# An MLP by two halves of its inner width in place of four quarters, with fixed weight slots

### What does this kernel compute?

```python
D_MODEL, DEPTH, D_FF = 1024, 4, 4096

def squared_relu_mlp(h, w1, w2):
    return jnp.square(jax.nn.relu(h @ w1)) @ w2

for i in range(DEPTH):                       # mixer: diff. attention, neighbourhood, grouped-query, Hyena
    mod = jnp.split((silu(c) @ ada_w[i] + ada_b[i])[:, None, :], 6, axis=-1)
    ...
    x = layer_norm(DN_ALPHA * x + mod[2] * mixer(...), ln_g[i, 0], ln_b[i, 0])
    f = squared_relu_mlp(modulate(x, mod[3], mod[4]), mlp_w1[i], mlp_w2[i])
    x = layer_norm(DN_ALPHA * x + mod[5] * f, ln_g[i, 1], ln_b[i, 1])
```

### Which lines change?

The inner width is taken in two halves of four column chunks each. `uT` doubles to 16 chunks of 128, `ring2` shrinks from four slots to three. The down projection of a half accumulates two pieces of 1024 rows in one bank, so a tile's half row is gated and added twice per MLP. Each weight piece of a half has a fixed slot, and the pieces are issued in the order of `MLP_PIECES`. The transposes of the third token block come after two blocks of `h @ w1` in place of four. ScalarE squares only the first chunk's first two blocks in the first half. VectorE's layer norm affine of tiles 4 to 11 is spread over three places.

```diff
-    k.uT = sbuf(k, "uT", [128, 8, T], BF16)
+    k.uT = sbuf(k, "uT", [128, 16, T], BF16)
-    k.ring2 = sbuf(k, "ring2", [128, 4, 8, 512], BF16)
+    k.ring2 = sbuf(k, "ring2", [128, 3, 8, 512], BF16)
...
-MLP_SLOTS = (0, 1, 3, 2, 6, 4, 5)
...
-def mlp_order(i, fb):
-    if fb == 0:
-        order = [("u", 0, 0), ("u", 0, 1), ("ada", 0), ("u", 1, 0), ("u", 1, 1), ("tr",), ("u", 0, 2), ("u", 1, 2), ("ada", 1), ("ada", 2)]
-    else:
-        order = [("u", 0, 0), ("u", 0, 1), ("u", 0, 2), ("ada", 0), ("u", 1, 0), ("u", 1, 1), ("u", 1, 2), ("ada", 1), ("ada", 2)]
-    return [o for o in order if o[0] != "ada" or i < DEPTH - 1]
-
-
-def squared_by(k, fb, tb):
-    return k.act_did if fb == 0 and tb < 2 else k.vec_did
+def mlp_order(i, half):
+
+    order = [("u", 0, 0), ("u", 0, 1), ("tr",), ("u", 0, 2), ("u", 1, 0), ("ada", 0), ("u", 1, 1), ("u", 1, 2), ("ada", 1),
+             ("u", 2, 0), ("u", 2, 1), ("ada", 2), ("u", 2, 2), ("u", 3, 0), ("ada", 3), ("u", 3, 1), ("ada", 4), ("u", 3, 2), ("ada", 5)]
+    return [o for o in order if (o[0] != "ada" or i < DEPTH - 1) and (o[0] != "tr" or half == 0)]
+
+
+MLP_PIECES = (("u", 0, 0), ("u", 1, 1), ("ada", 0, 2), ("ada", 1, 0), ("u", 2, 2), ("u", 3, 0), ("ada", 2, 1),
+              ("down", (0, 0), 3), ("down", (1, 0), 4), ("down", (0, 1), 5), ("ada", 3, 1), ("ada", 4, 1), ("down", (1, 1), 2), ("ada", 5, 1))
+
+
+def mlp_weights(k, i, half, n):
+
+    w = {}
+    for what, which, slot in MLP_PIECES:
+        if what == "u":
+            w["u", which] = k.weights.take((slot,), ("mlp_w1", i, 0, 512 * (4 * half + which)), gate=n)
+        elif what == "down":
+            kq, hf = which
+            w["down", kq, hf] = k.weights.take((slot,), ("mlp_w2", i, half * 2048 + kq * 1024, hf * 512), gate=n)
+        elif i < DEPTH - 1:
+            w["ada", which] = k.weights.take((slot,), ("ada_w", i + 1, 0, 512 * (6 * half + which)), gate=n)
+    return w
+
+
+def squared_by(k, half, c, tb):
+    return k.act_did if half == 0 and c == 0 and tb < 2 else k.vec_did
...
         for t in range(NT):
-            for cc in range(2):
-                pe.wait_ge(*squared_by(k, fb, t // 4).at("u", i, 2 * fb + cc, t // 4, 3))
+            for c in range(4):
+                pe.wait_ge(*squared_by(k, half, c, t // 4).at("u", i, half, c, t // 4, 3))
             for hf in range(2):
-                pe_out(k, (hs, fb), t, hf, lambda kc, t=t: k.uT[:, kc, t * 128:(t + 1) * 128], ws[hf], ALL7)
+                key = (hs, half)
+                b = k.banks.take(ALL7, "o", key, t, hf)
+                pe.wait_ge(*free_bank(k, "o", key, t, hf))
+                for kq in range(2):
+                    slot = slot_view(k, w["down", kq, hf])
+                    pe.wait_ge(*landed(k, w["down", kq, hf]))
+                    for kc in range(8):
+                        m = pe.matmul(k.ps[:, b, :], lhsT=k.uT[:, kq * 8 + kc, t * 128:(t + 1) * 128], rhs=slot[:, kc, :],
+                                      start=(kq == 0 and kc == 0), stop=(kq == 1 and kc == 7))
+                m.then_inc(*k.pe_did.up("o", key, t, hf))
...
-            elif o[0] == "tr":
-                for t in (4, 6, 8, 10):
-                    vec_affine(k, hs_in, (t, t + 1))
...
+                if half == 0 and c > 0 and tb == 0:
+                    for t in ((4,), (6, 8), (10,))[c - 1]:
+                        vec_affine(k, hs_in, (t, t + 1))
```

More of the change, by code:

```diff
@@ L426, in o_key, with pe_ada @@
 def o_key(hs):
-    return (hs, 3) if hs % 2 == 0 else hs
-def pe_ada(k, i, j, slots, gate=None):
+    return (hs, 1) if hs % 2 == 0 else hs
+def pe_ada(k, i, j, w):
     pe = k.pe
-    w = k.weights.take(slots, ("ada_w", i, 0, 512 * j), gate=gate)
     slot = slot_view(k, w)
@@ L708, in pe_mlp @@
     last = i == DEPTH - 1
-    k.weights.turn[MLP_SLOTS] = 0
     if i == 1:
@@ L713, in pe_mlp @@
         k.pool_at.setdefault(w0 + 1, []).append(("tabs", (9, 10, 11, 12, 13, 14, 15)))
-    for fb in range(4):
-        w1 = {}
-        for o in mlp_order(i, fb):
+    for half in range(2):
+        w = mlp_weights(k, i, half, n)
+        for o in mlp_order(i, half):
             if o[0] == "ada":
-                pe_ada(k, i + 1, 3 * fb + o[1], MLP_SLOTS, n)
+                pe_ada(k, i + 1, 6 * half + o[1], w["ada", o[1]])
             elif o[0] == "tr":
@@ L722, in pe_mlp @@
             else:
[L723 to L728, removed]
+                c, tb = o[1:]
+                slot = slot_view(k, w["u", c])
+                pe.wait_ge(*landed(k, w["u", c]))
                 pe.wait_ge(*k.act_did.at("hT", hs_in, tb))
                 for mb in range(4):
-                    b = k.banks.take(ALL7, "u", i, c, tb, mb)
-                    pe.wait_ge(*free_bank(k, "u", i, c, tb, mb))
+                    b = k.banks.take(ALL7, "u", i, half, c, tb, mb)
+                    pe.wait_ge(*free_bank(k, "u", i, half, c, tb, mb))
                     for kc in range(8):
@@ L735, in pe_mlp @@
                                       rhs=k.hT[:, kc, tb * 512:(tb + 1) * 512], start=(kc == 0), stop=(kc == 7))
-                    m.then_inc(*k.pe_did.up("u", i, c, tb, mb))
+                    m.then_inc(*k.pe_did.up("u", i, half, c, tb, mb))
                 if tb == 2:
-                    k.pe_did.also("w", w1[cc])
-        ws = [k.weights.take(MLP_SLOTS, ("mlp_w2", i, fb * 1024, hf * 512), gate=n) for hf in range(2)]
+                    k.pe_did.also("w", w["u", c])
         for t in range(NT):
-            for cc in range(2):
-                pe.wait_ge(*squared_by(k, fb, t // 4).at("u", i, 2 * fb + cc, t // 4, 3))
+            for c in range(4):
+                pe.wait_ge(*squared_by(k, half, c, t // 4).at("u", i, half, c, t // 4, 3))
             for hf in range(2):
-                pe_out(k, (hs, fb), t, hf, lambda kc, t=t: k.uT[:, kc, t * 128:(t + 1) * 128], ws[hf], ALL7)
+                key = (hs, half)
[8 more added lines that the diff above has]
+                m.then_inc(*k.pe_did.up("o", key, t, hf))
                 if t == NT - 1:
-                    k.pe_did.also("w", ws[hf])
-            if fb == 3 and not last and t in (5, 9):
+                    for kq in range(2):
+                        k.pe_did.also("w", w["down", kq, hf])
+            if half == 1 and not last and t in (5, 9):
                 for cp in range(4):
                     pe_tr(k, hs, 0 if t == 5 else 1, cp, ALL7)
-        k.pe_did.also("mlp_o", i, fb)
+        k.pe_did.also("mlp_o", i, half)
     k.pe_did.also("phase", n)
@@ L766, in act_mlp @@
                 continue
-            cc, tb = o[1:]
-            c = 2 * fb + cc
-            mine = squared_by(k, fb, tb) is k.act_did
+            c, tb = o[1:]
+            mine = squared_by(k, half, c, tb) is k.act_did
             for mb in range(4):
-                b = k.banks.of("u", i, c, tb, mb)
-                act.wait_ge(*k.pe_did.at("u", i, c, tb, mb))
+                b = k.banks.of("u", i, half, c, tb, mb)
+                act.wait_ge(*k.pe_did.at("u", i, half, c, tb, mb))
                 if r >= 4:
@@ L775, in act_mlp @@
                 act.activation(k.r32[:, r % 4, :], k.ps[:, b, :], AF.Relu).then_inc(*k.act_did.up("r", i, r))
-                k.banks.leave(k.act_did, "u", i, c, tb, mb)
+                k.banks.leave(k.act_did, "u", i, half, c, tb, mb)
                 if mine and mb > 0:
-                    act_square(k, i, r - 1, c, tb, mb - 1)
-                k.r_free[r % 4] = squared_by(k, fb, tb).at("u", i, c, tb, mb)
+                    act_square(k, i, r - 1, half, c, tb, mb - 1)
+                k.r_free[r % 4] = squared_by(k, half, c, tb).at("u", i, half, c, tb, mb)
                 r += 1
             if mine:
-                act_square(k, i, r - 1, c, tb, 3)
-        if fb == 3:
+                act_square(k, i, r - 1, half, c, tb, 3)
+        if half == 1:
             for p in range(6):
@@ L791, in act_mlp, with act_square @@
                             act_hT(k, hs, p // 2, cp)
-def act_square(k, i, r, c, tb, mb):
+def act_square(k, i, r, half, c, tb, mb):
     act = k.act
     act.wait_ge(*k.act_did.at("r", i, r))
-    act.activation(k.uT[:, (c % 2) * 4 + mb, tb * 512:(tb + 1) * 512], k.r32[:, r % 4, :], AF.Square).then_inc(*k.act_did.up("u", i, c, tb, mb))
+    act.activation(k.uT[:, c * 4 + mb, tb * 512:(tb + 1) * 512], k.r32[:, r % 4, :], AF.Square).then_inc(*k.act_did.up("u", i, half, c, tb, mb))
 def vec_mlp(k, i, n):
@@ L804, in vec_mlp @@
     r = 0
-    for fb in range(4):
-        for o in mlp_order(i, fb):
+    for half in range(2):
+        for o in mlp_order(i, half):
             if o[0] == "ada":
-                vec_ada(k, i + 1, 3 * fb + o[1])
-            elif o[0] == "tr":
-                for t in (4, 6, 8, 10):
-                    vec_affine(k, hs_in, (t, t + 1))
-            else:
-                cc, tb = o[1:]
-                c = 2 * fb + cc
+                vec_ada(k, i + 1, 6 * half + o[1])
+            elif o[0] == "u":
+                c, tb = o[1:]
```

(27 more changed lines are left out.)

### Where does the old version spend its time?

How to read it: one execution, slowest core, us unless ns; L and a number is a source line. 1 busy time by engine, 2 the same in 40 slices (tenths; PEclk the granted TensorE clock), 3 DMA queues, 4 the chain that set the end, 5 groups by cost and what they waited for, 6 DMA issues and landing times.

```text
span 4382.1 us, 50882 instructions; the slowest of 8 cores (4321.2 to 4382.1 us)
## 1 busy us (share of the span) xinstructions
PE 3389.2 (77%) x17860; PEld 1530.6 (35%) x17860; DVE 2243.1 (51%) x3598; ACT 1289.7 (29%) x1996; POOL 242.9 (6%) x295
## 2 busy tenths in 40 slices
PE   1598747777999768779996677799955677777996
PEld 1133323443444323234443322244432333333442
DVE  0243055456456343564566754545676455545557
ACT  2333223554212313342114365421222200004111
POOL 1000100000000000000000000000011100000000
PEclk8566879888999879889998788899977788888998
DMA  9312822103753625437643310366244534336311
GB/s 178 96 51 64 156 47 39 30 11 49 116 92 53 116 36 92 73 55 113 90 73 62 49 20 10 64 101 97 40 84 86 105 106 106 96 101 106 49 29 58
DMA packets 258348, 328.64 MB, mean 75 GB/s; under 512 B 16178, under 2 KB 228691, under 8 KB 258100
## 3 DMA queue, kind: packets, MB, share of 16 engines
q0 software_dynamic: 211760, 254.72, 34.9%
q1 hardware_dynamic: 46340, 70.67, 5.3%
HBM read 507.12 MB, written 26.28 MB: 122 GB/s over the span
## 4 chain that ended last, share of the span: by engine, by line
PE 62%; DVE 13%; DMA 13%; issue 7%; ACT 5%; DVEq 0%; POOL 0%; SPq 0%; ACTq 0%; POOLq 0%
PE psall L560 17%; PE psall L734 15%; DVE rec L2292 4%; PE psall L1741 4%; PE psall L1181 3%; PE psall L1197 3%; PE psall L916 3%; PE psall L1834 3%; DMA ring<-ada_w 2%; PE psall L931 2%; PE psall L1893 2%; PE psall L1728 2%; DMA ring<-mlp_w 2%; PE psall L1875 2%; DMA ring<-hy_w_in 1%
## 5 line engine op out<-in xcount | busy, mean ns | idle before, releaser
L734 PE MATMUL psall<-hT,ring 128*128 128x512 bf16 x3072 | 687.9, 387 | 59.1 <-DMA ring<-mlp_w 36.0
L560 PE MATMUL psall<-ring,uT 128*128 128x512 bf16 x3072 | 670.5, 380 | 11.3 <-DVE x L853 11.3
L2062 ACT ACTIVATE PT<-psall 128x1024 bf16<-128x1024 f32 (+4 forms) x480 | 462.3, 1009 | 440.7 <-PE psall L1834 209.9
L775 ACT ACTIVATE r<-psall 128x512 f32<-128x512 f32 x384 | 229.1, 598 | 963.7 <-PE psall L734 951.1
L643 DVE TENSOR_TENSOR psall<-psall,gate_bc 128x512 f32<-128x512 f32 x480 | 322.3, 695 | 348.1 <-PE psall L560 348.0
L734 PEld LDWEIGHTS psall<-hT,ring 128*128 128x128 bf16 x3072 | 304.0, 99 | 434.0 <-issue 86.8
L560 PEld LDWEIGHTS psall<-ring,uT 128*128 128x128 bf16 x3072 | 300.2, 98 | 375.0 <-issue 19.0
L821 DVE TENSOR_TENSOR uT<-r 128x512 bf16<-128x512 f32 x320 | 221.5, 692 | 402.8 <-ACT r L775 402.8
L1741 PE MATMUL psall<-ring,hT 128*128 128x512 bf16 x1056 | 282.6, 423 | 37.8 <-ACT qTc L1974 13.6
L853 DVE TENSOR_TENSOR x<-psall,x 128x512 f32<-128x512 f32 x384 | 237.6, 681 | 0.0
L2292 DVE RECIPROCAL rec<-psall 128x512 f32<-128x512 f32 x48 | 161.2, 3358 | 115.3 <-PE psall L1896 105.7
(11 more groups left out here) (208 smaller groups left out, 4021.9 us busy)
## 6 DMA issues: line engine op xcount, KB each, us to landing
ring<-mlp_w POOLq DMA_DIRECT2D x64, 1024.0 KB, 11.6
ring<-ada_w POOLq DMA_DIRECT2D x48, 1024.0 KB, 17.7
ring<-hy_w_in POOLq DMA_DIRECT2D x18, 1024.0 KB, 11.4
ring<-da_w_qkv POOLq DMA_DIRECT2D x14, 1024.0 KB, 13.5
ring<-na_w_qkv POOLq DMA_DIRECT2D x14, 1024.0 KB, 11.1
ring<-Cm POOLq DMA_DIRECT2D x12, 1024.0 KB, 6.3
tab<-na_tab POOLq DMA_DIRECT2D x16, 768.0 KB, 7.2
Ht<-Hscr SPq DMA_DIRECT2D x96, 128.0 KB
```

The costliest lines, as they stand in the source:

```text
L560: m = pe.matmul(k.ps[:, b, :], lhsT=lhs(kc), rhs=slot[:, kc, :], start=(kc == 0), stop=(kc == 7))
L734: m = pe.matmul(k.ps[:, b, :], lhsT=slot[:, kc, mb * 128:(mb + 1) * 128], rhs=k.hT[:, kc, tb * 512:(tb + 1) * 512], start=(kc == 0), stop= ...
L775: act.activation(k.r32[:, r % 4, :], k.ps[:, b, :], AF.Relu).then_inc(*k.act_did.up("r", i, r))
L2062: act.activation(a.PT[:, n % 4, :, 0:width], k.ps[:, p:p + 2, 0:width], AF.Exp, scale=0.125).then_inc(*k.act_did.up("P", i, run, n))
```

### What were the times without the change?

| what | value |
|---|---|
| three runs | 4372.1, 4486.6, 4738.6 us (median 4486.59) |
| profiled execution | 4383.15 us, span of the slowest core 4382.1 us |
| spans of the eight cores | 4321.2 to 4382.1 us |
| mean granted TensorE clock of the cores | 0.863 to 0.872 |
| PE busy | 3389.2 us, 77% |
| DVE (VectorE) busy | 2243.1 us, 51% |
| ACT (ScalarE) busy | 1289.7 us, 29% |
| `h @ w1` matmuls, L734, x3072 | 687.9 us busy, 59.1 idle before |
| down projection matmuls, L560, x3072 | 670.5 us busy, 11.3 idle before |
| gate multiplications, L643, x480 | 322.3 us busy |
| residual adds of the MLP, L853, x384 | 237.6 us busy |

### What was predicted before the run?

The prediction took TensorE to bound the kernel inside the MLP. It summed 50 us gained against 57 lost, so 4383 plus 7 gave 4390 us, range 4335 to 4480.

### Did it help?

The kernel now needs 3.1% more time.

The changed kernel took 4498.3 us at its best, and against the kernel before its ratio is 1.031, with a 95% interval of 1.021 to 1.041: slower by about 3%. The whole comparison was run a second time with nothing edited and gave 1.022 (1.017 to 1.028), so slower again, by an interval that reaches a little under 2%. In some executions the cores of one die, or of both, run at a lower clock for a large part of the time; the ratios and best times leave these out, and where a profile fell into one, its rows are taken from a core of the other die.

What follows compares the result with a forecast made beforehand.

Steps and rivals of the forecast that it cites:

- That TensorE bounds the MLP, and that fewer gate multiplications gain nothing where VectorE hides: Inside the MLP, TensorE's matmul chain sets the time; halving gate multiplications and residual adds gains nothing where VectorE already hides.
- The end of the last MLP, 20 us gained: Final down projection of the last MLP: two quarters' 120 us become about 100 for the half, 20 us gained.
- The start of the MLPs, 20 us gained: MLP starts: most of TensorE's 36.0 us wait for second-slot weights goes, less waits for earlier transposes: 20 us gained.
- About 10 us gained at the end of the other MLPs: Ends of the other three MLPs: the same relief as in the last MLP gives perhaps 10 us together.
- Near 10 us per half, 57 us over the six halves: Modulation weights 2 to 5 loaded serially through slot 1: waits near 10 us per half, 57 us lost over six.
- The strongest way to the other side, loads in flight together that land later than the sum had it: Serial loads: shared queues, colliding cores make each 14 us or more; a half loses 25 us, about 4480 us; chance 0.14.

### Why was the prediction wrong?

The prediction was 4390 us and no change that matters; the kernel became 2 to 3% slower. **The main cause is that four of the six modulation weight pieces of each half pass through one slot, each loaded only after TensorE has used the one before, so TensorE waits 106.8 us for them in all, and its matmuls run slower after such waits.** With the halves, the work and the traffic kept and only slots and load order changed, these waits fell to nothing and the kernel took 4349.5 us, beside 4380.7 and 4381.1 for the kernel before. With the quarters of before and only this slot rule put in (two of the three pieces behind the first one in one slot, in every second quarter), it took 4488.6 us.

- **That TensorE bounds the MLP, and that fewer gate multiplications gain nothing where VectorE hides:** right. VectorE's busy time fell by 217 us in the changed kernel and as much in the one with other slots, which was only 31 us faster than before.
- **The end of the last MLP, 20 us gained:** right. The last down projections and VectorE's rest took 98.3 us in place of 120.3, so 22 us.
- **The start of the MLPs, 20 us gained:** right in size on the slowest core, where TensorE's wait for MLP weights fell from 36.0 to 15.6 us, but the step took all 36.0 us for the second slot's. Only 22.6 us were, all of them gone; the rest is the first piece of the last MLP, which still waits. Elsewhere the gain is smaller: one core went from 16.7 to 12.0, and the mean of the eight from 27 to 13 us. The earlier transposes cost almost nothing: the wait for their result went from 21.8 to 23.7 us.
- **About 10 us gained at the end of the other MLPs:** right in direction, too small. The two waits of 3.5 and 2.8 us before the transposes are gone from each of the three, 18.9 us together.
- **"Near 10 us per half, 57 us over the six halves": this step failed.** It counted what TensorE would wait for modulation weights loaded one after another through the one slot. The chain of serial loads was the right mechanism, but it measured 17.8 us per half, 107 us. The sum let a load land 8.6 us after its issue plus about 5 us for each one ahead of it, and so had waits of about 1, 4.5, 2 and 2 us for the third to the sixth piece of a half. In the first half of the first MLP on the slowest core they were 5.0, 7.5, 3.9 and 2.5: with five pieces in flight the third landed 17.3 us after its issue (13.4 assumed), the fourth 22.4, and the last two, each with only one block of matmuls to cover it, 11.6 and 9.7. When three down pieces were issued earlier, out of their way, the waits fell to 59.7 us and the kernel took 4395.9 us.
- **What a wait does to the matmuls behind it: the term was missing.** The sum took the clock as 1.00 throughout the MLP. On a core that never read 0.81, the time of the MLP matmuls was still 18 us above the same core of before (1369.5 against 1351.5), and 16 us in the quarters with the slot rule: after a wait TensorE works at a granted clock of 0.50 for some microseconds. On the slowest core it was 64 us (1422.5 against 1358.4), the rest being stretches at a granted clock of 0.81, which cost about 18 us per half's down projection.
- **The strongest way to the other side, loads in flight together that land later than the sum had it:** this is what happened, and it was given too small a chance (0.14). Its price, 25 us lost per half and 4480 us, came near by some luck: it put all 25 us down to late loads, and measured were 17.8 us of waits per half and about 11 of slower matmuls, against gains of 61 us where the sum had 50.

The terms come near the time that the MLPs took. On the cores that ended last the four MLPs took 129.9 us more than before (1624.3 against 1494.4 us), and the terms are 106.8 of waits and 64.1 of matmul time, less 20.4 at the starts, 18.9 before the transposes and 7.8 of waits for VectorE's adds: 123.8. The rest of the program, the end behind the last matmul included, took 14.8 us less. On core 3, which never read 0.81 in the second run of the changed kernel, the MLPs took 93.3 us more (1564.1 against 1470.8), and the terms are 99.6 + 18.0 - 4.7 - 18.9 - 7.7 = 86.3. Some 6 or 7 us stay unexplained on both.

What stays open is the origin of the 0.81 stretches. They are not needed for the kernel to be slower, and neither halves nor waits bring them for certain: cores 4 to 7 of the kernel with other slots showed none, nor did any core of the quarters with 91 us of waits, nor cores 0 to 3 of the halves with 60 us. The changed kernel showed them in both its profiles, on all eight cores and on four. Whether the change brings them, or only meets them, no run here decides: the other cores of two of these profiles read the same 0.81 for far longer.

### What carries over to other kernels?

Count a slot plan in time, not in slots: for each piece, the matmul time between the release of its slot and its use must exceed the landing time of a load with everything else that is issued beside it. Here two blocks of matmuls, 13.8 us, stood against loads of 17 and 22 us, and one block, 6.9 us, against 9.7 and 11.6 us, although three other slots were free when the half began, and the same work with other slots took 4349.5 us where the kernel before took 4381. Loads not needed soon should not be issued together with one that is on the path. And price a wait of TensorE above its length: here 16 to 18 us of slower matmuls came with about 90 to 100 us of waits, and 64 us on the slowest core, which also read 0.81.

### What did the runs show of the hardware?

TensorE can stay at a granted clock of 0.81, between its two levels (0.50 for 1.2 GHz, 1.00 for 2.4 GHz), through 101 us of matmuls without a pause, and several cores do it at the same place of their work. Here are cores 3 and 6 of the changed kernel's first profile in the same two windows:

```profile
core 3: us, PE busy (x), PEclk, DMA share, GB/s
1181.00:1263.00 82.00, 82.00 (x381) 1.00 0.09 13
2097.00:2198.00 101.00, 101.00 (x386) 0.81 0.07 11
core 6: us, PE busy (x), PEclk, DMA share, GB/s
1181.00:1263.00 82.00, 82.00 (x314) 0.81 0.00 0
2097.00:2198.00 101.00, 101.00 (x460) 0.98 0.19 30
```

Cores 0, 1 and 2 read 0.81 in the second window as well, and core 7 in the first. In this profile and in the second one of the changed kernel a stretch, with short breaks in it, lasts 136 to 163 us, and the cores of a pair (0 and 1, 2 and 3, 4 and 5, 6 and 7) have theirs at almost the same times.

The same level comes with the other kernels too. In the profile of the halves with other slots, cores 0 to 3 read 0.81 for 518 to 679 us each and cores 4 to 7 never; in that of the halves with three down pieces issued early, cores 4 to 7 read it for 1189 to 1213 us and cores 0 to 3 never. Here is the last MLP of the first of these, on a core of either kind:

```profile
core 0: us, PE busy (x), PEclk, DMA share, GB/s
4053.00:4390.00 337.00, 334.73 (x1260) 0.81 0.25 49
core 4: us, PE busy (x), PEclk, DMA share, GB/s
4000.00:4327.00 327.00, 321.55 (x1503) 0.99 0.31 59
```

It is not bound to the MLPs either: on cores 2 and 3 of that profile it stands from about 288 to 1103 us, with short breaks, before the first MLP begins.

The Trainium skill, TensorE: Matmul & The Clock Gate, section on the HAM clock gate, tells of a peak-current limiter that takes a whole die to 13/16 of the clock (0.812) once three of its cores run dense matmuls, and holds it while the load lasts. The level agrees with the 0.81 here. That a whole die goes down is not seen plainly: the two pairs of a die have some of their stretches at different times. These times are counted from each core's own start, though, and no view here shows how far apart the cores start. The condition does not suffice, if the eight cores run side by side: in the kernel before all of them were busy with MLP matmuls for 59.6 to 60.0 of the 60 us from 1240 to 1300 us at 1.00, and none read 0.81 in the whole span, with TensorE busy for 77 or 78% of it.
